# Table blocks of a two-phase decoder kernel: a quarter cast by their own loads, gate rows turned by TensorE, selection parts in eight places

## The diff under test

- Of every four table blocks, the one with index 3 modulo 4 is no longer cast in DRAM and loaded by SyncE. GpSimd's queue loads it from the float32 table into SBUF, cast on the way (`raw_u`, `raw_v`), anew in each of the 8 units. 96 pairs are cast in DRAM, 64 of them before unit 0 begins.
- The value blocks have five slots as before: three for the blocks that SyncE loads, two, in turn, for those of GpSimd (`vslot`, `vturn`).
- The two gate rows are turned by TensorE into an 8 x 256 tile and written to DRAM by rows of 512 bytes; the wait for them and the broadcast load of `gate1` stand in the own stage, behind the loads of the keys and of x.
- In the own stage the 18 selection parts of a block are laid in eight places (`SEL_AT`) in place of four (`SEL`).

```diff
--- before.py
+++ after.py
@@ -31,11 +31,12 @@
 JOIN = 3
 WCOLS = 2304
 SEL = (6, 5, 4, 3)
+SEL_AT = (5, 3, 2, 2, 1, 2, 2, 1)
 SEL_END = 11
 OWN_TILES = 3
 U_PARTS = {0: ((1, 63, 52),), 1: ((0, 42, 70),), 2: ((1, 63, 44),), 3: ((1, 42, 40), (44, 63, 14)), 4: ((1, 63, 38),), 5: ((1, 42, 36),)}
 V_PARTS = {0: 38, 1: 38, 2: 38, 3: 36, 4: 36}
-NCONV = 56
+NCONV = 48
 NCONV_PRE = 12
 
 C_ID, C_IOTA, C_TRIL, C_TRIU, C_CAUS, C_ONES, C_NEG, C_IOTA16, C_BA, C_BB = (
...
@@ -230,7 +232,7 @@
                 return u * 84 + k
             return u * 84 + (2 * k + 2 if k < 32 else 64 + (k - 32) * 5 / 8)
 
-        halves = sorted([(table, i) for table in ("u", "v") for i in range(NE)], key=due)
+        halves = sorted([(table, i) for table in ("u", "v") for i in range(NE) if i % 4 < 3], key=due)
 
         def convert(e, i0, i1):
 
...
@@ -347,11 +349,9 @@
                         load_ada(48 + g)
                     e.dma_start(out=pwst[:].rearrange("p (g d) -> p g d", g=4), in_=pool_w.rearrange("g c d -> c g d")).then_inc(s_c, 16)
 
-                    e.wait_ge(v_pre, SET2)
-                    for r, c0 in ((0, 16), (1, 40)):
-                        e.dma_start(out=grs[r].rearrange("(c p) -> p c", p=128), in_=modT[:, c0:c0 + 8], allow_slow_non_contiguous=True).then_inc(s_g2, 16)
-                    e.wait_ge(s_g2, 32)
-                    e.dma_start(out=gate1[:], in_=grs[0].partition_broadcast(128)).then_inc(s_g2, 16)
+                    e.wait_ge(a_gt, 1)
+                    for r in range(2):
+                        e.dma_start(out=grs[r].rearrange("(c p) -> c p", p=128), in_=grow8[:, r * 128:(r + 1) * 128]).then_inc(s_g2, 16)
 
                 @block.gpsimd
                 def _(e):
@@ -363,11 +363,11 @@
                         e.wait_ge(p_S, 2 * c + 2)
                         e.dma_start(out=winb[:, c, 0:512], in_=wiv[:, c, 0:512]).then_inc(s_win, 16)
                         e.dma_start(out=winb[:, c, 768:1792], in_=wiv[:, c, 512:1536]).then_inc(s_win, 16)
-                    for i in range(8):
-                        e.wait_ge(p_S, 20 + 3 * i)
+                    for i in range(10):
+                        e.wait_ge(p_S, 16 + 3 * i)
                         convert(e, i, i + 1)
                     e.wait_ge(p_S, NPRE - 1)
-                    convert(e, 8, NCONV_PRE)
+                    convert(e, 10, NCONV_PRE)
                     e.wait_ge(s_win, 304)
 
                 @block.tensor
@@ -447,6 +447,11 @@
                                              in_=Sf[hf][:, c * 128:(c + 1) * 128], identity=ident)
                         if c % 2:
                             tr.then_inc(p_ST, 1)
+                    e.wait_ge(v_pre, SET2)
+                    for r, c0 in ((0, 16), (1, 40)):
+                        tr = e.transpose(out=bk(7)[0:8, r * 128:(r + 1) * 128], in_=modT[:, c0:c0 + 8], identity=ident)
+                    tr.then_inc(p_gt, 1)
+                    e.wait_ge(a_gt, 1)
                     e.wait_ge(s_c, 32)
                     for g in range(4):
                         e.wait_ge(s_ad[g], 16 * 13)
@@ -535,6 +540,8 @@
                     e.wait_ge(p_S, NPRE)
                     e.copy(out=Sf[0][:, 0:512], in_=bk(0)).then_inc(a_S, 1)
                     e.copy(out=Sf[0][:, 512:1024], in_=bk(1)).then_inc(a_S, 1)
+                    e.wait_ge(p_gt, 1)
+                    e.copy(out=grow8[:], in_=bk(7)[0:8, 0:256]).then_inc(a_gt, 1)
                     for c in range(8):
                         e.wait_ge(p_pf, c + 1)
                         e.copy(out=winb[:, c, 1792:2304], in_=bk((7, 2, 3)[c % 3])).then_inc(a_pf, 1)
@@ -909,6 +916,8 @@
                         e.dma_start(out=kst2[hi][:], in_=kk).then_inc(s_k, 16)
                     for i in range(2, 4):
                         load_x(i)
+                    e.wait_ge(s_g2, 32)
+                    e.dma_start(out=gate1[:], in_=grs[0].partition_broadcast(128)).then_inc(s_g2, 16)
                     for c in range(8):
                         if c >= 2:
                             e.wait_ge(v_wo, c - 1)
@@ -1552,34 +1561,38 @@
                                 e.wait_ge(s_g2, 48)
                                 weigh(0)
                                 weigh(1)
-                            select(b, SEL[0])
+                            select(b, SEL_AT[0])
                             heads(b)
                             if b == 0:
                                 for g in range(8):
                                     fold(g)
                                     if g in (3, 5, 7):
                                         weigh((g + 1) // 2)
-                            select(b, SEL[1])
+                            select(b, SEL_AT[1])
                             update(b, 0)
+                            select(b, SEL_AT[2])
                             gated(b, 0)
+                            select(b, SEL_AT[3])
                             if b == 0:
                                 for g in range(8, 12):
                                     fold(g)
                                     if g in (9, 11):
                                         weigh((g + 1) // 2)
-                            select(b, SEL[2])
                             update(b, 1)
+                            select(b, SEL_AT[4])
                             gated(b, 1)
+                            select(b, SEL_AT[5])
                             if b == 0:
                                 for g in range(12, 16):
                                     fold(g)
                                     if g == 13:
                                         weigh(7)
-                            select(b, SEL[3])
                             residual(b, 0)
+                            select(b, SEL_AT[6])
                             if b + 1 < NB:
                                 evac_T(b + 1)
                             center2(b, 0)
+                            select(b, SEL_AT[7])
                             residual(b, 1)
                             center2(b, 1)
                     select(NB, SEL_END)
...
@@ -1675,6 +1688,14 @@
                 return 4 - vbank(u) + 2 + i % 2
 
             LASTV = NU * HB - 32
+
+            def vslot(c):
+
+                return 3 + c // 4 % 2 if c % 4 == 3 else c % 4
+
+            def vturn(c):
+
+                return c // 8 if c % 4 == 3 else c // 4
 
             def kept(i):
 
@@ -1758,7 +1779,7 @@
                 @block.sync
                 def _(e):
                     def load_u(c):
-                        if c >= NU * HB:
+                        if c >= NU * HB or c % 4 == 3:
                             return
                         if c >= NUB:
                             e.wait_ge(p_sc, c - NUB + 1)
@@ -1767,19 +1788,19 @@
                         e.dma_start(out=ut[c % NUB][:], in_=UTs[(c // HB % 2) * HB + c % HB]).then_inc(s_ut[c % NUB], 16)
 
                     def load_v(c):
-                        if c >= NU * HB:
+                        if c >= NU * HB or c % 4 == 3:
                             return
                         if c >= LASTV:
                             e.wait_ge(p_v, (NU - 1) * 2 * HB)
-                            e.wait_ge(s_vt[c % NVB], 16 * (c // NVB))
-                            e.dma_start(out=kept(c - LASTV), in_=Vbs[1, (NU - 1) % 2 * 32 + c - LASTV]).then_inc(s_vt[c % NVB], 16)
+                            e.wait_ge(s_vt[vslot(c)], 16 * vturn(c))
+                            e.dma_start(out=kept(c - LASTV), in_=Vbs[1, (NU - 1) % 2 * 32 + c - LASTV]).then_inc(s_vt[vslot(c)], 16)
                             return
                         if c >= NVB:
                             e.wait_ge(p_v, 2 * (c - NVB + 1))
                         u, m = c // HB, c % HB
                         if c < NE:
                             e.wait_ge(s_cv[c % 4], 16 * (c // 4 + 1))
-                        e.dma_start(out=vt[c % NVB][:], in_=Vbs[m // 32, (u % 2) * 32 + m % 32]).then_inc(s_vt[c % NVB], 16)
+                        e.dma_start(out=vt[vslot(c)][:], in_=Vbs[m // 32, (u % 2) * 32 + m % 32]).then_inc(s_vt[vslot(c)], 16)
 
                     def load_h2(p):
                         if p:
...
@@ -2107,6 +2128,25 @@
                         e.wait_ge(v_o, 8 * p + m + 1)
                         e.dma_start(out=out[n * 128:(n + 1) * 128, (m // 4) * 512:(m // 4 + 1) * 512], in_=accs(m % 4, m // 4)).then_inc(s_out, 16)
 
+                    def raw_u(c):
+
+                        if c >= NUB:
+                            e.wait_ge(p_sc, c - NUB + 1)
+                        e.dma_start(out=ut[c % NUB][:], in_=put[c % NE]).then_inc(s_ut[c % NUB], 16)
+
+                    def raw_v(c):
+
+                        m = c % HB
+                        block = pv[m // 32, (c // HB % 2) * 32 + m % 32]
+                        if c >= LASTV:
+                            e.wait_ge(p_v, (NU - 1) * 2 * HB)
+                            e.wait_ge(s_vt[vslot(c)], 16 * vturn(c))
```

(56 more changed lines are left out.)

## What the kernel has to compute

```python
def reference(x, c, ...):                       # x (2, 8192, 1024), float32
    mod = silu(c) @ ada_w + ada_b
    shift1, scale1, gate1, shift2, scale2, gate2 = split(mod, 6)
    h = modulate(rmsnorm(x, norm1_g), shift1, scale1)
    mix = token_mixer(h, ...)                   # gated linear attention + causal pooling, then w_out
    x = x + gate1[:, None, :] * mix
    h = modulate(rmsnorm(x, norm2_g), shift2, scale2)
    ffn = peer_ffn(h, ...)                      # below
    x = x + gate2[:, None, :] * ffn
    return rmsnorm(x, final_g)

def peer_ffn(h, w_q, sub_k1, sub_k2, expert_u, expert_v):
    qp = (ht @ w_q).reshape(T, 8, 2, 128)
    v1, i1 = top_k(qp[:, :, 0] @ sub_k1.T, 16)  # 128 keys each
    v2, i2 = top_k(qp[:, :, 1] @ sub_k2.T, 16)
    top_s, pos = top_k(all 256 sums v1 + v2, 16)
    idx = (i1 * 128 + i2)[pos]                  # of 16384 experts
    gates = softmax(top_s)
    act = gelu(h . expert_u[idx]) * gates
    return act @ expert_v[idx]                  # per token, 8 heads x 16 experts
```

## The kernel as it stood

| | |
|---|---|
| device time, median of 3 (lowest, highest) | 3010.92 us (2998.7, 3203.54) |
| the profiled execution | 2996.47 us, span of its slowest core 2994.7 us |
| spans of the 8 cores | 2971.7 to 2994.7 us, granted TensorE clock 0.931 to 0.936 |
| busy: TensorE, VectorE, ScalarE, GpSimd | 2575.5, 1856.9, 1051.4, 357.1 us |
| chain that ended last | PE 54%, DMA 9%, DVE 4%, issue 3% |
| `scores`, L1839 | x4096, mean 385 ns |
| `values`, L1852 | x3840, mean 381 ns |
| cast of a u block, issue on GpSimd, L242 | x128, mean 503 ns |
| copy of `rep` on GpSimd, L2084 | x256, mean 429 ns |
| hardware DMA queue q1 | 373.08 MB, 42.1% of 16 engines |
| software DMA queue q0 (the casts) | 110.66 MB, 23.7% of 16 engines |
| 1150 to 1200 us | TensorE busy 21.16 of 50 us, granted clock 0.68, DMA share 0.84 |
| 1800 to 2000 us | TensorE busy 197.44 of 200 us, granted clock 1.00, DMA share 0.55 |

### Profiler output for the unedited kernel

One profiled execution on the slowest core, in us unless ns is written; L12 is line 12 of the kernel. 1 busy time (PEld: TensorE's weight loads), 2 busy tenths in 40 slices (PEclk: granted clock), 3 DMA queues, 4 the chain that ended last, 5 costly groups with the idle time before them and its releaser, 6 DMA issues.

```text
span 2994.7 us, 56319 instructions; the slowest of 8 cores (2971.7 to 2994.7 us)
## 1 busy us (share of the span) xinstructions
PE 2575.5 (86%) x16094; PEld 1291.6 (43%) x16094; DVE 1856.9 (62%) x5876; ACT 1051.4 (35%) x2175; POOL 357.1 (12%) x745
## 2 busy tenths in 40 slices
PE   4998379899326995867999999999999999999998
PEld 2555245455113452333444444544444444444443
DVE  5554245767588783767578868877887852660113
ACT  2774255556223340222314413413432431431221
POOL 0100011111033111112101101001110000110000
PEclk9999679999756997988999999999999999999999
DMA  8998576656689879879756665565555454555554
GB/s 250 236 242 138 105 147 161 140 149 130 131 124 152 188 185 156 166 156 174 175 161 175 176 168 149 145 171 159 170 176 153 141 156 137 169 169 149 154 155 169
DMA packets 227551, 487.33 MB, mean 163 GB/s; under 512 B 47506, under 2 KB 50596, under 8 KB 223028
## 3 DMA queue, kind: packets, MB, share of 16 engines
q1 hardware_dynamic: 202212, 373.08, 42.1%
q0 software_dynamic: 25040, 110.66, 23.7%
HBM read 520.84 MB, written 104.87 MB: 209 GB/s over the span
## 4 chain that ended last, share of the span: by engine, by line
PE 54%; DMA 9%; DVE 4%; issue 3%; ACT 1%; POOL 0%; SPq 0%; DVEq 0%; POOLq 0%; ACTq 0%
PE ps L1839 25%; PE ps L1852 24%; DMA d_ut<-UTs 4%; PE ps L1822 4%; DMA d_vt<-Vbs 2%; DVE d_ohA L1996 1%; PE ps L1862 1%; DMA d_g<-Vbs 1%; DMA Vbs<-pv 1%; DVE d_ohA L1993 1%; ACT d_gl L1951 0%; SPq L1788 0%; DMA sq<-scs 0%; DVE d_acc L2009 0%; DVE d_acc L2012 0%
## 5 line engine op out<-in xcount | busy, mean ns | idle before, releaser
L1839 PE MATMUL ps<-d_h2tt,d_ut 128*128 128x512 bf16 x4096 | 988.2, 385 | 52.1 <-DMA d_ut<-UTs 47.2
L1852 PE MATMUL ps<-d_vt,d_g 128*128 128x512 bf16 x3840 | 917.9, 381 | 43.2 <-DMA d_vt<-Vbs 40.1
L1951 ACT ACTIVATE d_gl<-ps 128x512 bf16<-128x512 f32 x512 | 305.9, 598 | 976.6 <-PE ps L1839 943.2
L1839 PEld LDWEIGHTS ps<-d_h2tt,d_ut 128*128 128x128 bf16 x4096 | 403.3, 99 | 550.9 <-issue 86.2
L1852 PEld LDWEIGHTS ps<-d_vt,d_g 128*128 128x128 bf16 x3840 | 346.8, 98 | 400.1 <-issue 53.9
L2044 DVE TENSOR_TENSOR d_g<-d_gl,d_g 128x512 bf16<-128x512 bf16 x512 | 216.9, 424 | 467.1 <-ACT d_gl L1951 463.2
L1908 ACT CAST d_g<-ps 128x512 bf16<-128x512 f32 x512 | 294.4, 582 | 67.9 <-PE ps L1822 67.8
L1994 DVE TENSOR_TENSOR d_ohB<-iotab,d_rep 128x2048 bf16<-128x2048 bf16 x256 | 316.8, 1237 | 0.0
L1822 PE MATMUL ps<-d_ohA,d_ohB 128*128 128x64 bf16 x4096 | 212.0, 200 | 83.9 <-DVE d_ohA L1996 82.1
L1822 PEld LDWEIGHTS ps<-d_ohA,d_ohB 128*128 128x128 bf16 x4096 | 193.7, 102 | 199.8 <-issue 105.7
L1993 DVE TENSOR_TENSOR d_ohA<-iotab,d_rep 128x1024 bf16<-128x1024 bf16 x256 | 176.8, 691 | 40.2 <-POOL d_rep L2084 39.1
(11 more groups left out here) (262 smaller groups left out, 2521.7 us busy)
## 6 DMA issues: line engine op xcount, KB each, us to landing
d_ut<-UTs SPq DMA_DIRECT2D x512, 256.0 KB, 3.0
d_vt<-Vbs SPq DMA_DIRECT2D x480, 256.0 KB, 3.0
UTs<-put POOLq DMA_DIRECT2D x128, 256.0 KB, 8.5
Vbs<-pv POOLq DMA_DIRECT2D x128, 256.0 KB, 8.7
f_adt<-adaT SPq DMA_DIRECT2D x48, 512.0 KB, 9.3
f_xt<-x_pre SPq DMA_DIRECT2D x48, 512.0 KB, 7.7
sq<-scs POOLq DMA_DIRECT2D x120, 128.0 KB, 3.6
scs<-o_ssb SPq DMA_DIRECT2D x40, 256.0 KB, 5.5
```

The lines of the kernel that those rows point to most:

```text
L1839: mm = e.matmul(bk(sbank(u, i)), lhsT=uv[:, c8, :], rhs=h2v[:, c8, :], start=(c8 == 0), stop=(c8 == 7))
L1852: mm = e.matmul(bk(b0 + j), lhsT=act[:, i, j * 128:(j + 1) * 128], rhs=vv[:, i % 2, :], start=(i == 0), stop=(i == HB - 1))
L1951: e.activation(out=gl[i % 2][:], in_=bk(sbank(u, i)), func=AF.Gelu).then_inc(a_gelu, 1)
```

## Expected

Three places were taken to have their own limits, the later units, at 98% TensorE, nothing to win. From about 3000 us, -33 - 65 - 3 + 73 = -28 us gave 2972 us, between 2900 and 3040 us.

## Measured

Slower: a run takes 3.2% more time than it did.

| | before | changed |
|---|---|---|
| device time, median (lowest, highest) | 3088.93 us (2998.7, 3203.54), 4 runs | 3240.84 us (3113.8, 3324.75), 4 runs |
| ratio of the executions compared | 1 | 1.0315, 95% interval 1.0187 to 1.0444 |
| executions compared | 2998.7 and 3010.92 us | 3083.89, 3100.98 and 3113.8 us |
| profiled execution (spans of the cores) | 2996.47 us (2971.7 to 2994.7) | 3113.8 us (3061.9 to 3112.0) |

For the kernel before that is 3000.9 us on the chip of the first experiments, for the changed kernel 3099.6 us (mean of its three). The loss is clear, for the whole interval lies above 1; whether it is over 2% is not settled, as the interval begins at 1.9%.

The account below looks back on a forecast made before the run.

Parts of the forecast that it names:

- the new wait: GpSimd's queue: cast load of a score block waits for scores ahead of the copy; 0.7 us, 15 times a unit, +73 us.
- The way to the other side: VectorE, held idle 1.5 us each time, falls behind with selection parts; cast loads land late; 1.6 us each, +168 us, 3070 us.
- Gate rows: Seam between prefix and own stage: TensorE's 46.5 us wait for the small key tables shrinks; -33 us.
- Table blocks: First two dense units: casting 96 pairs instead of 128 cuts TensorE's waits for late value and score blocks; -65 us.
- Selection places: Own stage: finer selection places move the same work; -3 us.

Follow-up runs that it names:

- the first experiments: On their chip the unchanged kernel before took 3000.9 us (2993.44 to 3008.14, 4 executions).

## Afterwards

### Why the prediction was wrong

The prediction was 2972 us (2900 to 3040 us), a small gain, as a sum of -33, -65, -3 and +73 us. The kernel became 3.15% slower (1.0187 to 1.0444), 3084 to 3114 us.

**Main cause.** In GpSimd's queue the cast load of a score block, with its wait for the scores of the step before, stands ahead of the copy of `rep`, from which VectorE builds the one-hot set that TensorE wants next. TensorE's idle time ahead of `build_G`, the matmuls that take this set, rose from 83.9 to 257.6 us. With only that order turned, the copy first and then the cast loads, all else of the change in place, the idle time fell to 92.2 us and the kernel took 2907.3 us instead of 3099.6 us: 192 us, more than the whole loss. (Some 180 us of it lie in the dense stage, the last one, which is all that this edit touches.) The change without this order is 94 us faster than the kernel before.

**The step that failed: the size of the new wait.** The prediction named the mechanism and its 105 places (the step pairs at which such a cast load is issued, 15 a unit in seven units), but gave each 0.7 us, 73 us in all; by its own figures it was 0.82 us, 86 us in all (a set that ends at 1907.3 us and is wanted at 1906.48 us), which would have made the forecast 2985 us, still a small gain. The trace of the changed kernel shows 1.6 us of idling and 1.76 us lost at such a place. The estimate took the release as free: it let the issue start when the scores end, put issue and copy behind it (0.50 and 0.35 us) with 0.18 us until VectorE starts, and so had the one-hot set start 1.03 us after the scores. Measured were 0.55 us from the end of the scores to the start of the cast load, 0.53 us of issue, 0.35 us of copy and 0.18 us until VectorE starts, 1.60 us in all; and from the end of the set to `build_G` another 0.25 us, which had been left out as well. 0.82 us, 0.57 us more up to the start of the set and 0.25 us behind its end make 1.64 us, about the 1.60 us of idling in the trace. The slack, 0.64 us, was used up already, so every such part counts in full.

**How it splits.** With the wait kept ahead of the copy and the loads put behind it the changed kernel took 3001.6 us: wait and issue cost 94 and 98 us, and 95 and 85 us if only the dense stage is counted. In the kernel before, the wait alone, with no cast load, cost 67 us, close to the 73 us of the prediction, which however was to cover the issue too. With the cast load of a value block alone left ahead of the copy, the changed kernel took 2918.7 us, 11 us more than with none: an issue costs little where its wait is met before and the set is not late.

**The way to the other side had the size, for other reasons.** The prediction named as the strongest way to a loss 1.6 us at each place, +168 us, 3070 us; the idle time ahead of `build_G` grew by 174 us. That the size fits is luck, for neither of its two reasons is borne out. Late cast loads did not show (5.9 us of waits on value blocks from `pv`, none on score blocks from `put` on any core). VectorE behind with its selection parts is not needed: between 2500 and 2520 us, where VectorE does no selection work and had been idle 3.14 us for the copy, the stalls in the trace are the same, 1.45 and 1.60 us. The chance of a loss over 2%, 0.11, was too small.

**Gate rows: right.** Forecast -33 us, for turning the rows on TensorE and loading the keys ahead of the gate. The wait of TensorE for the keys fell from 46.5 to 12.9 us, and the gate-row part alone made the kernel before 30 us faster (ratio 0.9899, 0.9862 to 0.9935). SyncE had sat behind the element-wise writes, 49.5 us on the slowest core and 44.4 to 50.4 us on all eight; in the trace before, the load of `gate1` is issued at 322.24 us, 34 us after TensorE's last group of the prefix has begun and run its 1.89 us (286.66 to 288.55 us), and x and the keys behind it.

**Table blocks: right in kind, too large.** Forecast -65 us, for fewer late table blocks in the first two dense units. The part was not run alone; by difference it is some -45 to -52 us, and of that 31 us come ahead of the dense stage, where no table block is waited for, and may belong to the parts acting together. TensorE's waits on table blocks fell from 87.3 to 41.0 us (47.2 us with the copy first). What is left lies partly where there had been little: with the copy first TensorE waits 18.8 us for value blocks after 1400 us, before the change 4.2 us. The loads of value blocks by SyncE land in 4.0 us instead of 3.0 us beside the cast loads. TensorE's granted clock moved too: before, it was 0.68 from 1150 to 1200 us, between its two levels, where TensorE was busy 21.16 of 50 us; with the copy first no stretch of 50 us between 900 and 1400 us had less than 0.97. What share of the gain that is was not separated.

**Selection places: mis-sized.** Forecast -3 us for laying the selection parts in eight places; alone they made the kernel before 19 us faster (ratio 0.9938, 0.9911 to 0.9965), and TensorE's wait for the state update fell from 12.7 to 0.5 us. The prediction had looked at how much work was moved and not at what waits behind it.

Without the failed step the sum comes out near: -33 - 65 - 3 = -101 us were forecast, and -94 us measured with the copy first. That is luck in part, for the table blocks were put some 13 to 20 us too high and the places 12 to 16 us too low.

### What to carry to other kernels

Before an instruction with a wait goes into an in-order queue, ask what stands behind it and who needs that next: here one wait and one issue ahead of a copy cost some 180 us, and with the two turned the waits on table blocks grew only from 41.0 to 47.2 us. Price a hand-over between engines from rows that show one, from the end of the releasing instruction to the start of the released one; here three hand-overs (0.55, 0.18 and 0.25 us) are more than the issue and the copy between them (0.53 and 0.35 us). And where a stage has its slack in tenths of a microsecond, a part that only moves work can be worth tens of microseconds: 19 us won by the selection places, some 180 us lost by the order of the queue.

### What the runs showed of the hardware

- After a release by TensorE, GpSimd's cast load starts 0.54 to 0.55 us after the modelled end of the last matmul (1905.74 to 1906.29 us in the changed kernel, 2455.33 to 2455.87 us with the copy first). Its copy starts 0.25 us after it (2487.64 to 2487.89 us in the kernel before with the wait added, 2510.27 to 2510.52 us in the changed kernel with the wait ahead of the copy and the loads behind it). Why the two differ was not tested.
- The issue holds the queue for 0.53 us, while the block lands after 4.4 us in the median (`d_ut` from `put`). The Trainium skill, page "Perfetto Trace Analysis", section "DMA Instruction — SWDGE (GPSIMD)", says that the profiled interval of such a DMA is the making of its descriptors and ends before the data has moved; by that the trace agrees, 0.53 us against 4.4 us.
- Which engine can issue a load that casts no run here shows, for only GpSimd's queue carries one. The Trainium skill, page "DMA: Bandwidth & Descriptors", section "SWDGE vs HWDGE vs iDMA", ties a cast during a DMA to GpSimd; by that the loads could not have been moved to SyncE, and their place in GpSimd's queue is what a kernel can choose.
- A quarter of the blocks through cast loads moved the software queue from 23.7% to 32.8% of the 16 engines' span and the hardware queue from 42.1% to 31.3%, for 110.66 to 161.00 MB and 373.08 to 305.95 MB. Share times span over bytes is an estimate of how long a megabyte keeps all 16 engines busy: 6.4 and 6.3 us in the software queue, 3.4 and 3.2 us in the hardware queue, before and after. The software queue carries other loads besides, so this is no price of the cast alone.
- The gate rows, written element by element from a transposed view, landed 50.1 us after the issue; SyncE waited 49.5 us for them. With rows of 512 bytes no transfer on that tensor took more than 11.6 us in the changed kernel, 15.3 us with the gate-row part alone.
